# Triangular solves beside the input projection: the low part of the weight tiles moved from VectorE to GpSimd, with larger solve shares per slot and an earlier fetch for the state passes

## The chip, the cores and the metric

The kernel runs on 1 core of one Trainium2 chip. The metric is the device time of one execution in microseconds (us), the median of 3 runs. Engine names follow the profile: PE is TensorE's matmuls, PEld its weight loads, DVE is VectorE, ACT is ScalarE, POOL is GpSimd, SP is SyncE, which here only issues DMAs.

## What is computed

One layer of a bidirectional encoder over 1024 + 256 tokens. The input projection `u @ w_in` has 53 column tiles of 128, and its columns feed two branches: a gated delta rule in chunks of 64 tokens, run forward and backward, and attention with axial rotary positions. After them come a merge, an MLP and a gated per-layer embedding. The part that the change touches is the projection and, beside it, the triangular systems of the delta rule:

```python
proj = u @ w_in
...
a = jnp.where(strict, jnp.einsum("bhncd,bhnsd->bhncs", kb, k) * decay, 0.0)
sol = lax.linalg.triangular_solve(a + jnp.eye(DN_CHUNK, dtype=a.dtype), rhs,
                                  left_side=True, lower=True, unit_diagonal=True)
...
_, o = lax.scan(step, s0, xs)
```

There are 160 such 64 x 64 matrices for each direction (10 token tiles, 8 heads, 2 chunks), and the state passes (`lax.scan`) need the inverse of each.

## The kernel before, in words

The work runs in phases with a barrier between them: head (norm and transposes), projection (`phase_proj`), state passes (`phase_delta`), attention, tail. The change is in the projection.

**The projection's tiles.** Float32 products are made of split parts: each weight tile is rounded to a high part on ACT (`Ring.high`, L176) and the remainder, the low part, is one subtraction of 128x1024 elements (`Ring.low`, L185), on DVE. PE then does high*high, high*low and low*high in one accumulation (L714), and it starts tile t when the low part of t is there (`ring.split`). SP loads weight tile t + 2 (L169) when the low part of tile t is made. The 53 tiles come in the order `TILES_IN`; ten of them, at places 20, 22, 24, 36, 38, 40, 42, 44, 46 and 48, are attention heads ("rope" tiles), which I call head 36 and so on by their place. The others from place 19 on are plain: one activation and one store.

**A head's path.** When PE has finished head t, ACT copies and squares it (`rope_in`, L737, L738) and that frees the PSUM accumulator. SP swaps its halves by DMA (L525). In the next tile, t + 1, PE multiplies the squares by ones (L641, after the 5th of the tile's eight k steps) and waits there for the squares; ACT turns that into the root (L765, L782). DVE rotates it in slot t + 2 (`rotate`, L940 to L944), then ACT rounds it (`rope_high`, L818), DVE makes the remainder (`rope_low`, L949), and SP stores both parts (L531).

**The order of work.** Each engine has its own program, a loop over t written out by hand, and does its steps strictly in that order. ACT in turn t does: the front of tile t - 1, the high part of weight t + 1, the root of head t - 1, and last `rope_high` of head t - 2, which waits for DVE's rotate. DVE in slot t does: the low part of weight t + 1, rotate of head t - 2, this slot's share of the solves, `rope_low` of head t - 2.

**The solves.** 128 of a direction's 160 matrices are inverted first, one to a partition ("wide", 62 steps, `wide_step`), then the other 32, spread over 4 partitions each ("rest", 63 steps, `rest_step`). A step is two products (L964 or L984), a wait, two additions (L968 or L988), a wait; all operands lie in SBUF. `solve_shares` deals the steps to the slots from 25 on: each slot adds a room, a cost in ns, and takes steps while the room holds them. Between wide and rest stand two empty slots. There POOL stores the wide inverses to DRAM (L621), fetches unit rows (L622), waits for the store, and loads the rest matrices (L626). After the last rest step POOL stores their inverses (L630).

**The end of the phase.** In turn N_IN - 1 = 52 SP waits for the last heads' stores, loads the inputs of the first state pass (L1044 to L1048), waits for POOL's last store, loads the inverses (L1058), and only then stores the last gate tile (L500).

Of the kernel before, what the change touches and what calls it, by code (L numbers as in the profile page):

```python
# [37 lines left out]
CH = 64  # L38
SERIES = 8
NC_TILE = P // CH  # L40
SPLIT = 4
# [95 lines left out]
def sb(nc, ctx, name, shape, dt=F32):  # L137
    return ctx.enter_context(nc.sbuf_tensor(name, shape, dt))
# [191 lines left out]
def proj_tiles():  # L330

    order = [("ab", 0)] + [("qk", j) for j in range(2 * QKH)] + [("v", j) for j in range(VH)] + [("av", j) for j in range(AKV)]
    plain = [("z", j) for j in range(VH)] + [("gate", j) for j in range(2 * KT)]
    ropes_at = (20, 22, 24, 36, 38, 40, 42, 44, 46, 48)
    total = len(order) + len(plain) + len(ropes_at)
    while len(order) < total:
        if len(order) in ropes_at:
            order.append(("rope", ropes_at.index(len(order))))
        else:
            order.append(plain.pop(0))  # L340
    return order


TILES_IN = proj_tiles()
N_IN = len(TILES_IN)
DECAY_AT = 13
SOLVE_AT = 25


def proj_weight(w_in, t):  # L350
    kind, j = TILES_IN[t]
    c0 = {"ab": C_AB, "qk": C_Q, "v": C_V, "av": C_AV, "z": C_Z, "gate": C_GATE, "rope": C_AQ}[kind] + j * P
    return w_in[:, :, c0:c0 + P]
# [35 lines left out]
WIDE = P  # L389
REST = NT * VH * NC_TILE - WIDE  # L390
# [3 lines left out]
def solve_shares():  # L394

    cost = lambda elements: 4 * (elements + 120)
    wide = [cost((i + 1) * (CH - 2 - i)) for i in range(WIDE_STEPS)]
    rest = [cost((i // SPLIT + 1) * (CH - 1 - i)) for i in range(REST_STEPS)]
    shares, slot = {}, SOLVE_AT
    for name, costs in (("wide", wide), ("rest", rest)):  # L400
        done = room = 0
        while done < len(costs):
            room += 5800 if slot < N_IN + 2 and TILES_IN[slot - 2][0] == "rope" else 13600
            first = done
            while done < len(costs) and (room >= costs[done] or slot >= N_IN + 1):
                room -= costs[done]
                done += 1
            shares[slot] = shares.get(slot, []) + [(name, first, done)]
            slot += 1
        slot += 2  # L410
    return shares


SHARES = solve_shares()


def phase_proj(core, io, ct, ring, u_hi, u_lo, cols, w_in, dst, state_src):
# [11 lines left out]
    S = type("Sems", (), {n: core.sem(n) for n in names})  # L429
# [29 lines left out]
    with ExitStack() as c2:  # L459
# [4 lines left out]
        y, sq, r = big("y"), big("sq"), big("r")  # L464
# [15 lines left out]
        mats = [sb(nc, c2, f"solve_{d}", [P, CH, CH]) for d in range(2)]  # L480
        HALF_ROWS = (CH // SPLIT) * CH
        work = [sb(nc, c2, f"solve_work_{d}", [P, HALF_ROWS + 288]) for d in range(2)]
        rest = [t[:, 0:HALF_ROWS].rearrange("p (r c) -> p r c", c=CH) for t in work]
        flat = lambda ap: ap.rearrange("d n h p t -> d (n h p t)").rearrange("d (m r c) -> d m r c", r=CH, c=CH)
        a_all, u_all = flat(d_at), flat(d_u)
# [7 lines left out]
        with nc.Block() as block:  # L493
            @block.sync
            def _(e):
                def store_plain(t):
                    kind, j = TILES_IN[t]
                    n = plain.index(t)
                    acc_is_taken(e, t)
                    e.dma_start(d_z[j] if kind == "z" else d_gate[j], out[n % 2][:, :]).then_inc(out_stored[n % 2], 16)  # L500
# [6 lines left out]
                def store_turned(t):  # L507
                    kind, j = TILES_IN[t]
                    n = turned.index(t)
                    for c in range(3):  # L510
                        aux_is_taken(e, u_of("turn", t, c))
                    to = {"qk": d_qk, "v": d_v, "av": d_av}[kind]
                    e.dma_start(to[:, :, j * P:(j + 1) * P], tk[n % 2][:, :].rearrange("p (t c) -> p t c", c=P)).then_inc(turn_stored[n % 2], 16)
# [58 lines left out]
                for t in range(N_IN + 4):  # L572
                    if t + 2 < N_IN:
                        ring.load(e, t + 2, proj_weight(w_in, t + 2))
                    if t == 1:
                        e.dma_start(cos[:, :], io["c_cos"]).then_inc(S.tables_landed, 16)
                        e.dma_start(sin[:, :], io["c_sin"]).then_inc(S.tables_landed, 16)
                    if kind_of(t - 1) in ("z", "gate"):
                        store_plain(t - 1)
                    if kind_of(t - 1) == "rope":  # L580
                        swap_halves(t - 1)
                    if kind_of(t - 3) == "qk" and t - 3 in turned:
                        store_turned(t - 3)
                    if kind_of(t - 2) in ("v", "av"):
                        store_turned(t - 2)
                    if kind_of(t - 2) == "qk":
                        store_head(t - 2)
                    if t == 4:
                        store_rows()
                    if t == 5:  # L590
                        store_decay_rows()
                    if 0 <= t - DECAY_AT + 2 < NT:
                        load_scores(t - DECAY_AT + 2)
                    if 0 <= t - DECAY_AT < NT:
                        store_scores(t - DECAY_AT)
                    if kind_of(t - 2) == "rope":
                        store_rope(t - 2)
                    if t == N_IN - 1:
                        heads_are_stored(e)
                        load_state_inputs(e, 0, first, state_src, S.first_landed)  # L600
                        e.wait_ge(S.first_zeroed, 1)
                        e.wait_ge(S.u_stored, 32 + 32 * SPLIT)
                        load_state_inverses(e, 0, first[5], d_u, S.first_landed)
# [4 lines left out]
            @block.gpsimd  # L608
            def _(e):
                for i in range(NT):  # L610
                    z = i % 2
                    e.wait_ge(dc_landed[z], 80 * (i // 2) + 80)
                    e.wait_ge(S.ex_ready, i + 1)
                    e.tensor_tensor(exb[:, z], em[:, z], rf[:, z, :, 1, :], ALU.mult).then_inc(S.exb_ready, 1)
                for z in range(2):
                    e.wait_ge(dc_stored[z], 64 * (NT // 2))
                for d in range(2):
                    e.dma_start(mats[d][:, :, :], a_all[d, 0:WIDE]).then_inc(S.solve_landed, 16)
                e.wait_ge(S.wide_done, 1)
                for d in range(2):  # L620
                    e.dma_start(u_all[d, 0:WIDE], mats[d][:, :, :]).then_inc(S.u_stored, 16)  # L621
                    e.dma_start(rest[d], io["c_unit_rows"].rearrange("p (r c) -> p r c", c=CH)).then_inc(S.unit_landed, 16)  # L622
                e.wait_ge(S.u_stored, 32)
                for d in range(2):
                    for q in range(SPLIT):
                        e.dma_start(mats[d][q * REST:(q + 1) * REST, :, :], a_all[d, WIDE:]).then_inc(S.rest_landed, 16)  # L626
                e.wait_ge(S.rest_done, 1)
                for d in range(2):
                    for q in range(SPLIT):
                        e.dma_start(u_all[d, WIDE:].rearrange("m (r q) c -> q m r c", q=SPLIT)[q], rest[d][q * REST:(q + 1) * REST]).then_inc(S.u_stored, 16)  # L630
                e.wait_ge(S.u_stored, 32 + 32 * SPLIT)
# [220 lines left out]
            def _(e):  # L852
# [141 lines left out]
                def solve(t):  # L994
                    for name, first, last in SHARES.get(t, ()):
                        for i in range(first, last):
# [4 lines left out]

                for t in range(1, max(N_IN + 2, max(SHARES) + 1)):
                    if is_conv(t - 1):
                        taps(t - 1)
                    if t == 1:
                        soft_in()
                    if t + 1 < N_IN:
                        ring.low(e, t + 1)
                    if t == 1:
                        softplus()  # L1010
                    if t == 2:
                        take_sums()
                    if kind_of(t - 2) == "qk":
                        scale(t - 2)
                    if t == 3:
                        finish_cols()
                    if 0 <= t - DECAY_AT < NT:
                        scores(t - DECAY_AT)
                    if 0 <= t - DECAY_AT + 1 < NT:
                        exponents(t - DECAY_AT + 1)  # L1020
                    if kind_of(t - 2) == "rope":
                        rotate(t - 2)
                    solve(t)
                    if kind_of(t - 2) == "rope":
                        rope_low(t - 2)
# [1133 lines left out]
```

## Time and profile before

| what | value |
|---|---|
| median of 3 runs | 2984.56 us (2984.12 to 2986.53) |
| profiled execution, its own time | 2985.77 us |
| its span | 2984.0 us, mean granted clock 0.983 of full speed |
| PE busy | 2859.1 us, 96% of the span |
| DVE busy | 1532.9 us, 51% |
| POOL busy | 318.0 us, 11% |
| granted clock in 40 slices | 9 or more in 38 of them, 8 in the first, 7 in the 13th |
| projection, about | 60 to 891 us of the span |

A busy share is an average over the whole span, and the engines' loads differ greatly between the phases, so the views by time (windows, timeline) are read for the projection. The clock is given as a share of full speed: 1.00 is the level of 2.4 GHz and 0.50 that of 1.2 GHz. In the timeline a row gives start, duration, engine, line, operation, output<-input, and in brackets the idle time before it and what ended it; "xN" merges N like instructions, and the duration is then that of all of them.

### The profile page before, as it was taken

How to read it: one execution, taken by the hardware profiler on the slowest of the kernel's cores; microseconds unless marked ns; L12 is line 12 of the kernel's file. 1: busy time of each engine (PE TensorE's matmuls, PEld its weight loads, DVE VectorE, ACT ScalarE, POOL GpSimd, SP SyncE). 2: the span in 40 equal slices, each digit the busy share in tenths (PEclk: the TensorE clock that was granted, in tenths of full speed). 3: DMA queues.
4: the chain of work that ended last, by engine and by line, in shares of the span. 5: the costliest groups of instructions: out<-in, count | busy, mean ns of one | idle time of the engine just before them, and what ended most of it. 6: DMA issues, size and time to landing. Idle time of an engine off the chain costs nothing. (4 is left out here: it accounts for less than half of the span.)

```text
span 2984.0 us, 40618 instructions
## 1 busy us (share of the span) xinstructions
PE 2859.1 (96%) x17223; PEld 2428.1 (81%) x17223; DVE 1532.9 (51%) x2116; ACT 921.9 (31%) x1236; POOL 318.0 (11%) x418
## 2 busy tenths in 40 slices
PE   6999999999996999899989999999999999999998
PEld 5878888878776999788877788888888888888787
DVE  4556647997682444577743441334334434434732
ACT  4674443124421212344434321411111111111321
POOL 0000110000005666000012001100000000000200
PEclk8999999999997999999999999999999999999999
DMA  6136975226657664211045531111111111110221
GB/s 200 58 90 173 242 212 165 89 64 200 154 166 227 186 182 120 77 36 36 19 143 204 187 124 52 36 36 36 43 36 36 36 42 36 36 39 32 62 55 51
DMA packets 304499, 299.64 MB, mean 100 GB/s; under 512 B 53478, under 2 KB 258864, under 8 KB 303552
## 3 DMA queue, kind: packets, MB, share of 16 engines
q1 hardware_dynamic: 297824, 261.47, 29.5%
q0 software_dynamic: 6496, 35.59, 3.4%
q8 instruction: 137, 2.24, 0.3%
q14 instruction: 42, 0.34, 0.0%
HBM read 205.67 MB, written 84.79 MB: 97 GB/s over the span
## 5 line engine op out<-in xcount | busy, mean ns | idle before, releaser
L176 ACT ACTIVATE w_hi<-w_stage 128x1024 fp32r<-128x1024 f32 x149 | 157.2, 1056 | 951.3 <-PE psum L1695 929.3
L1695 PE MATMUL psum<-x_hi,w_hi 128*128 128x512 f32 (+1 forms) x1536 | 387.1, 360 | 7.8 <-issue 4.7
L1695 PE MATMUL psum<-x_lo,w_hi 128*128 128x512 f32 (+1 forms) x1536 | 384.1, 358 | 0.0
L1695 PE MATMUL psum<-x_hi,w_lo 128*128 128x512 f32 (+1 forms) x1536 | 383.1, 358 | 0.0
L714 PE MATMUL psum<-u_hi,w_hi 128*128 128x512 f32 (+1 forms) x1272 | 341.6, 377 | 18.6 <-DVE w_lo L185 11.1
L1978 DVE TENSOR_TENSOR tail_h<-tail_h,psum 128x1280 f32<-128x1280 f32 x136 | 202.0, 1486 | 248.8 <-PE psum L1695 248.7
L714 PE MATMUL psum<-u_lo,w_hi 128*128 128x512 f32 (+1 forms) x1272 | 319.0, 359 | 0.0
L714 PE MATMUL psum<-u_hi,w_lo 128*128 128x512 f32 (+1 forms) x1272 | 318.1, 358 | 0.0
L1695 PEld LDWEIGHTS psum<-x_hi,w_hi 128*128 128x128 f32 x1536 | 256.6, 188 | 54.3 <-issue 8.1
L1695 PEld LDWEIGHTS psum<-x_lo,w_hi 128*128 128x128 f32 x1536 | 256.0, 188 | 45.7
L1695 PEld LDWEIGHTS psum<-x_hi,w_lo 128*128 128x128 f32 x1536 | 255.4, 188 | 45.5
L714 PEld LDWEIGHTS psum<-u_hi,w_hi 128*128 128x128 f32 x1272 | 216.0, 190 | 73.0 <-issue 26.6
L185 DVE TENSOR_TENSOR w_lo<-w_stage,w_hi 128x1024 fp32r<-128x1024 f32 x149 | 189.4, 1272 | 107.1 <-ACT w_hi L176 106.6
L714 PEld LDWEIGHTS psum<-u_lo,w_hi 128*128 128x128 f32 x1272 | 212.2, 189 | 37.8
L714 PEld LDWEIGHTS psum<-u_hi,w_lo 128*128 128x128 f32 x1272 | 212.0, 189 | 37.9
L2019 DVE SCALAR_TENSOR_TENSOR tail_g<-psum,tail_t 128x1280 f32<-128x1280 f32 x32 | 47.7, 1492 | 315.6 <-PE psum L1695 300.7
L1695 PE MATMUL psum<-tail_mid_hi,w_hi 128*128 128x512 f32 (+1 forms) x768 | 193.0, 359 | 4.1 <-DVE tail_h L1978 4.1
L1695 PE MATMUL psum<-tail_mid_lo,w_hi 128*128 128x512 f32 (+1 forms) x768 | 191.3, 357 | 0.0
L1695 PE MATMUL psum<-tail_mid_hi,w_lo 128*128 128x512 f32 (+1 forms) x768 | 191.1, 357 | 0.0
L1695 PEld LDWEIGHTS psum<-tail_mid_hi,w_hi 128*128 128x128 f32 x768 | 127.2, 188 | 30.7 <-issue 9.0
L864 DVE SCALAR_TENSOR_TENSOR pj_y<-psum,par,pj_y 128x1022 f32<-128x1022 f32 (+3 forms) x128 | 107.0, 878 | 87.0 <-ACT pj_y L725 85.3
L1695 PEld LDWEIGHTS psum<-tail_mid_hi,w_lo 128*128 128x128 f32 x768 | 127.4, 188 | 22.6
(230 smaller groups left out, 3894.7 us busy)
## 6 DMA issues: line engine op xcount, KB each, us to landing
w_stage<-in_w_in_dram SPq DMA_DIRECT2D x53, 512.0 KB, 5.2
w_stage<-in_w_up_dram SPq DMA_DIRECT2D x32, 512.0 KB, 4.2
w_stage<-in_w_down_dram SPq DMA_DIRECT2D x32, 512.0 KB, 3.6
dc_rows<-rows_gc_beta SPq DMA_DIRECT2D x40, 256.0 KB, 6.0
gates<-pj_out SPq DMA_DIRECT2D x16, 640.0 KB, 4.2
at_q_in<-at_qk SPq DMA_DIRECT2D x8, 1280.0 KB, 5.8
dn_o<-st_ob SPq DMA_DIRECT2D x80, 128.0 KB, 2.1
tail_g<-gates SPq DMA_DIRECT2D x16, 640.0 KB, 5.9
```

The costliest lines, as they stand in the source:

```text
L176: e.activation(self.hi[:, J % 2, :] if out is None else out, src, ACT.Copy).then_inc(self.high_done, 1)
L185: e.tensor_tensor(lo, src, hi.bitcast(F32), ALU.subtract).then_inc(self.split, 1)
L714: ins = e.matmul(acc_chunk(core, t % 2, c), w[:, k, :], xs[:, k, n0:n1], start=(k == 0 and n == 0), stop=(k == KT - 1 and n == 2))
L864: ins = e.scalar_tensor_tensor(y[:, n0:n1], acc[:, n0 + o:n1 + o], tap, y[:, n0:n1], ALU.mult, ALU.add)
L1695: ins = e.matmul(acc_chunk(core, t % 2, c), wt[:, k, cols], x(k)[:, n0:n1], start=(k == 0 and n == 0), stop=(k == n_k - 1 and n == 2))
L1978: e.tensor_tensor(hT[:, o, :], hT[:, o, :], acc_all(core, t % 2), ALU.add).then_inc(S.acc_free, 1)
L2019: e.scalar_tensor_tensor(relu, acc_all(core, t % 2), 0.0, tmp[:, :], ALU.max, ALU.mult).then_inc(S.acc_free, 1)
```

## The change

It does three things. The low parts of weights 26 to 52 (`LOW_AT` = 26) are made by POOL instead of DVE: POOL's program, which was four steps of DMA with waits between them, becomes a loop over these weights, with the store of the wide inverses ahead of the low part of weight `WIDE_END` + 2 = 41 and the loads of the rest matrices behind it; DVE's slots from 25 on have no low part. The rooms of `solve_shares` grow from 5800 to 7000 in slots that rotate a head and from 13600 to 14900 in the others, so that wide takes slots 25 to 39 (before: 25 to 41) and rest slots 42 to 49 (before: 44 to 51). SP loads the inputs of the first state pass in turn 51 instead of 52, ahead of the stores of the last two gate tiles.

```diff
@@ solve_shares @@
-            room += 5800 if slot < N_IN + 2 and TILES_IN[slot - 2][0] == "rope" else 13600
+            room += 7000 if slot < N_IN + 2 and TILES_IN[slot - 2][0] == "rope" else 14900
@@
 SHARES = solve_shares()
+LOW_AT = SOLVE_AT + 1
+WIDE_END = max(slot for slot in SHARES if any(name == "wide" for name, _, _ in SHARES[slot]))
@@ phase_proj, SP @@
-                    if t == N_IN - 1:
+                    if t == N_IN - 2:
                         heads_are_stored(e)
                         load_state_inputs(e, 0, first, state_src, S.first_landed)
@@ phase_proj, POOL @@
-                e.wait_ge(S.wide_done, 1)
-                for d in range(2):
-                    e.dma_start(u_all[d, 0:WIDE], mats[d][:, :, :]).then_inc(S.u_stored, 16)
-                    e.dma_start(rest[d], io["c_unit_rows"].rearrange("p (r c) -> p r c", c=CH)).then_inc(S.unit_landed, 16)
-                e.wait_ge(S.u_stored, 32)
-                for d in range(2):
-                    for q in range(SPLIT):
-                        e.dma_start(mats[d][q * REST:(q + 1) * REST, :, :], a_all[d, WIDE:]).then_inc(S.rest_landed, 16)
+                e.wait_ge(ring.split, LOW_AT)
+                for J in range(LOW_AT, N_IN):
+                    if J == WIDE_END + 2:
+                        e.wait_ge(S.wide_done, 1)
+                        for d in range(2):
+                            e.dma_start(u_all[d, 0:WIDE], mats[d][:, :, :]).then_inc(S.u_stored, 16)
+                            e.dma_start(rest[d], io["c_unit_rows"].rearrange("p (r c) -> p r c", c=CH)).then_inc(S.unit_landed, 16)
+                    ring.low(e, J)
+                    if J == WIDE_END + 2:
+                        e.wait_ge(S.u_stored, 32)
+                        for d in range(2):
+                            for q in range(SPLIT):
+                                e.dma_start(mats[d][q * REST:(q + 1) * REST, :, :], a_all[d, WIDE:]).then_inc(S.rest_landed, 16)
                 e.wait_ge(S.rest_done, 1)
@@ phase_proj, DVE @@
-                    if t + 1 < N_IN:
+                    if t + 1 < min(LOW_AT, N_IN):
                         ring.low(e, t + 1)
```

How the order of instructions moves is read in two places. The first is POOL's program in the second half of the projection, before (`solve` and `solve_work` are the matrices and the rest rows, `dn_u` the stored inverses):

```order
L618 DMA solve<-dn_at 128x4096 [waits dc_stored1_90,dc_stored0_89]
L618 DMA solve<-dn_at 128x4096
L621 DMA dn_u<-solve 128x4096 [waits wide_done_70]
L622 DMA solve_work<-in_c_unit_rows_dram 128x1024
L621 DMA dn_u<-solve 128x4096
L622 DMA solve_work<-in_c_unit_rows_dram 128x1024
L626 DMA solve<-dn_at 32x4096 [waits u_stored_72]
L626 DMA solve<-dn_at 32x4096 x7
L630 DMA dn_u<-solve_work 512x1x64 [waits rest_done_71]
```

And the same stretch of POOL's program now (its lines are 2 to 7 further on):

```order
L185 TENSOR_TENSOR w_lo<-w_stage,w_hi 128x1024 [waits w_high_3,w_split_4]
L185 TENSOR_TENSOR w_lo<-w_stage,w_hi 128x1024 [waits w_high_3] x14
L626 DMA dn_u<-solve 128x4096 [waits wide_done_70]
L627 DMA solve_work<-in_c_unit_rows_dram 128x1024
L626 DMA dn_u<-solve 128x4096
L627 DMA solve_work<-in_c_unit_rows_dram 128x1024
L185 TENSOR_TENSOR w_lo<-w_stage,w_hi 128x1024 [waits w_high_3]
L633 DMA solve<-dn_at 32x4096 [waits u_stored_72]
L633 DMA solve<-dn_at 32x4096 x7
L185 TENSOR_TENSOR w_lo<-w_stage,w_hi 128x1024 [waits w_high_3] x11
L637 DMA dn_u<-solve_work 512x1x64 [waits rest_done_71]
```

Twenty-seven subtractions have come in: 15 ahead of the store of the wide inverses, one between that store and the loads of the rest matrices, and 11 ahead of the store of the rest inverses. The waits for `wide_done` and `u_stored` now have low parts queued behind them, and the last store is behind the low part of weight 52.

The second place is DVE's program around the rotate of head 36 (slot 38), before; the first product row here is the 48th of the 62 wide steps:

```order
L964 TENSOR_TENSOR solve_work<-solve 128x720 x2
L968 TENSOR_TENSOR solve<-solve,solve_work 128x48x15 x2
L185 TENSOR_TENSOR w_lo<-w_stage,w_hi 128x1024
L940 TENSOR_TENSOR pj_tk<-pj_tk,pj_sin 128x1280
L941 TENSOR_TENSOR pj_s<-pj_s,pj_cos 128x1280
L942 TENSOR_TENSOR pj_s<-pj_s,pj_tk 128x1280
L944 TENSOR_TENSOR pj_s<-pj_s,pj_r 128x1280
L964 TENSOR_TENSOR solve_work<-solve 128x686 x2
```

And now, where the row of 486 elements is the 54th step:

```order
L971 TENSOR_TENSOR solve_work<-solve 128x486 x2
L975 TENSOR_TENSOR solve<-solve,solve_work 128x54x9 x2
L947 TENSOR_TENSOR pj_tk<-pj_tk,pj_sin 128x1280
L948 TENSOR_TENSOR pj_s<-pj_s,pj_cos 128x1280
L949 TENSOR_TENSOR pj_s<-pj_s,pj_tk 128x1280
L951 TENSOR_TENSOR pj_s<-pj_s,pj_r 128x1280
L971 TENSOR_TENSOR solve_work<-solve 128x440 x2
```

Six more wide steps (686, 650, 612, 572, 530 and 486 elements, four instructions each) stand ahead of the rotate of head 36, and no low part does.

## Rows read from the trace of the kernel before

**Rows 1.** Window of 20 us: busy us (count) of PE, PEld, DVE, ACT, POOL; clock, DMA, GB/s.
```profile
560.00:580.00 20.00, 20.00 (x104) 16.98 (x103) 19.73 (x18) 3.45 (x4) 0.00 (x0) 1.00 0.28 85
```
**Rows 2.** PE's waits of 430 to 900 us, in total, times, longest.
```profile
PE psum L714 <- DVE w_lo L185: 11.1, 4, 6.1
```
**Rows 3.** A window just after the second longest of these waits, columns as in rows 1.
```profile
642.00:645.00 3.00, 3.00 (x11) 2.48 (x10) 2.93 (x4) 0.00 (x0) 0.00 (x0) 0.52 1.04 272
```
**Rows 4.** ACT's timeline around the end of head 38, and two later places.
```profile
675.83 1.28 ACT L818 ACTIVATE pj_y<-pj_s 128x1280 fp32r<-128x1280 f32 x1 [12.39 <-DVE pj_s L944]
...
678.22 1.22 ACT L738 ACTIVATE pj_sq<-psum 128x1280 f32<-128x1280 f32 x1
...
682.27 0.69 ACT L765 ACTIVATE pj_r<-psum,eps 128x512 f32<-128x512 f32 x1 [0.58 <-PE psum L641]
...
842.22 0.69 ACT L765 ACTIVATE pj_r<-psum,eps 128x512 f32<-128x512 f32 x1 [1.11 <-PE psum L641]
...
890.98 1.24 ACT L731 ACTIVATE pj_out<-psum 128x1280 f32<-128x1280 f32 x1 [12.83 <-PE psum L714]
```
**Rows 5.** POOL's timeline in the score stage: two of its ten products.
```profile
293.23 2.39 POOL L614 TENSOR_TENSOR dc_exb<-dc_em,dc_rows 128x1024 f32<-128x1024 f32 x1 [13.98 <-ACT dc_em L831]
...
373.60 2.42 POOL L614 TENSOR_TENSOR dc_exb<-dc_em,dc_rows 128x1024 f32<-128x1024 f32 x1 [12.56 <-ACT dc_em L831]
```
**Rows 6.** DVE's timeline: low parts beside POOL's products, and one in the solve stage.
```profile
278.24 2.10 DVE L185 TENSOR_TENSOR w_lo<-w_stage,w_hi 128x1024 fp32r<-128x1024 f32 x1
...
294.62 2.08 DVE L185 TENSOR_TENSOR w_lo<-w_stage,w_hi 128x1024 fp32r<-128x1024 f32 x1
...
372.54 1.23 DVE L185 TENSOR_TENSOR w_lo<-w_stage,w_hi 128x1024 fp32r<-128x1024 f32 x1 [6.42 <-ACT w_hi L176]
...
498.86 1.22 DVE L185 TENSOR_TENSOR w_lo<-w_stage,w_hi 128x1024 fp32r<-128x1024 f32 x1
500.00 1.41 DVE L964 TENSOR_TENSOR solve_work<-solve 128x572 f32<-128x572 f32 x2
```
**Rows 7.** DVE's timeline: end of head 36's rotate, three later wide steps.
```profile
674.30 1.49 DVE L944 TENSOR_TENSOR pj_s<-pj_s,pj_r 128x1280 f32<-128x1280 f32 x1
675.71 1.65 DVE L964 TENSOR_TENSOR solve_work<-solve 128x686 f32<-128x686 f32 x2
...
696.13 1.14 DVE L964 TENSOR_TENSOR solve_work<-solve 128x440 f32<-128x440 f32 x2
...
718.15 0.46 DVE L968 TENSOR_TENSOR solve<-solve,solve_work 128x62 f32<-128x62 f32 x2
```
**Rows 8.** POOL's DMA issues (timeline); last, landing of the solve's DMAs (tile view).
```profile
718.90 0.54 POOL L621 DMA_DIRECT2D dn_u<-solve  x1 [280.78 <-DVE solve L968]
...
736.80 3.90 POOL L626 DMA_DIRECT2D solve<-dn_at  x8 [15.80 <-DMA dn_u<-solve]
888.35 5.13 POOL L630 DMA_DIRECT2D dn_u<-solve_work  x8 [147.65 <-DVE solve_work L988]
...
DMA to landing us min/median/max: 8.7/16.0/23.8
```
**Rows 9.** DVE's timeline: first rest product, the 51st of 63, last addition.
```profile
775.17 0.35 DVE L984 TENSOR_TENSOR solve_work<-solve_work,solve 128x63 f32<-128x63 f32 x2
...
875.90 0.58 DVE L984 TENSOR_TENSOR solve_work<-solve_work,solve 128x169 f32<-128x169 f32 x2
...
887.78 0.28 DVE L988 TENSOR_TENSOR solve_work<-solve_work 128x16 f32<-128x16 f32 x2
```
**Rows 10.** SP's and PE's timeline at the end of the phase.
```profile
899.60 0.62 SPq L500 DMA_DIRECT2D gates<-pj_out  x1
905.15 0.33 SPq L1044 DMA_DIRECT2D st_in_k<-dn_qk  x1
...
910.15 2.05 PE L1181 MATMUL psum<-first_u_b,st_knb 128*128 128x128 f32 x8 [19.20 <-POOL st_qd L1276]
```

## The prediction

> **What bounds the kernel now.** The change lies in the projection, so I read the views by time and not the shares of the page. In the windows of the solve stage PE and DVE are both full: PE 20.00 of 20 us, DVE 19.73 [rows 1]. PE is the wanted bound. DVE's queue is the second, and it reaches PE in two ways. One is direct: the low part stands in DVE's queue behind a solve share, and PE waited 11.1 us in four waits for it, the longest 6.1 us [rows 2]; that longest began with a weight load stuck behind the loads of the rest matrices. After the second longest the granted clock was 0.52 for 3 us, the level of 1.2 GHz instead of 2.4 [rows 3], so a long wait costs about 1.5 us on top. The other way is longer and is the one to follow. ACT must round head 36 (L818) before it may take head 38 out of PSUM, and it sat idle 12.39 us until DVE's rotate let it [rows 4]. It then had the squares of head 38 ready at 678.22 + 1.22 = 679.4 us, and PE's products with ones came out at 682.27 [rows 4]. So the slack between DVE's solve queue and PE is 2 to 3 us at a head. Whatever delays a rotate by more delays PE.
>
> **The cost of the low part on POOL.** The subtraction leaves DVE's queue, where it took 1.22 us, 1.14 to the next instruction's start [rows 6]. On POOL a product of the same 128x1024 elements, two operands in SBUF, took 2.39 us [rows 5]. POOL is nearly empty there, and ACT makes the high part early in the tile, so 2.4 us instead of 1.2 reach PE as nothing: the cover is the rest of a tile of 14.1 us (at the last one, ACT's wait of 12.83 and its own 1.24 [rows 4]). But the rows show a second cost. When DVE's low part began at 294.62, POOL's product had been running since 293.23, and the low part took 2.08 us instead of 1.23, ending at 296.70, just 1.08 after POOL's end at 295.62 [rows 5, 6]. DVE stood still until POOL was done. That happened in five of POOL's ten products, the first beside the low part at 278.24, always with 2.08 to 2.10 us [rows 6]. The other way round, POOL's product that began at 373.60, while DVE's low part ran until 373.77, took 2.42 [rows 5, 6].
>
> So a DVE instruction ready when POOL starts loses 2.39 + 1.08 - 1.23 = 2.24 us; where POOL first waits for a running one, about 0.05 less. I take 2.2. The trace shows this only for L185 and no solve step beside POOL, so the price for a solve step lies between 0 and 2.24 us per low part. I take the upper end because solve steps, like L185, are two-operand instructions with both operands in SBUF. Against the 1.14 saved, each low part then costs DVE 1.06 us more than now.
>
> The Trainium skill has a rule for this on its page "SBUF — State Buffer", section "Who interferes with whom": a VectorE instruction with two SBUF inputs and a GpSimd instruction that reads SBUF share one read interface, and the second to issue blocks fully until the first ends. By this rule every low part would block the solves, and the sum is the 3021 us below; by a price of 0, which the rows alone leave open, it is 2977, the first rival. The rows on L185 agree with it (2.08 instead of 1.23 us).
>
> **DVE up to head 36.** Rotate of head 36 now ends at 674.30 + 1.49 = 675.8 [rows 7]. Added ahead of it: six wide steps, which took 696.13 - 675.71 = 20.4 with a remainder (1.4) and a low part (1.1) among them, so 17.9 us [rows 7]; and 14 low parts (26 to 39) at 1.06, 14.8 us. It ends at 708.5. From there ACT takes 679.4 - 675.8 = 3.6 to the squares of head 38, 712.1, and PE's ones follow by 1 (before, PE came 2.8 later by itself). PE is at 713.1 where it was at 682.3: **30.8 us behind**, though it arrives there earlier by itself, with no low part to wait for.
>
> **DVE to the end of the solves.** From the 440-element step to the end of wide were 718.61 - 696.13 = 22.5 us [rows 7], with head 38's rotate (four like L944, 5.9) and two low parts (2.3), which are now elsewhere; a blocked 2.2 comes in. Wide ends at 708.5 + 16.5 = 725.0, before 718.6. Behind it nothing gets shorter: the store took 736.80 - 718.90 = 17.9, the loads 3.9 to issue and up to 23.8 to land [rows 8], 45.6 in all; the first rest product came 775.17 - 718.61 = 56.6 after wide's end [rows 9]. Between these ends I take 53, since head 40's swap queues beside the same loads. Rest starts at 778.0. It took 888.06 - 775.17 = 112.9 with seven low parts in it [rows 9]; seven at 1.06 more make 120.3, end 898.3.
>
> **From there to PE's end.** The last rotate that PE feels, head 46, now stands ahead of the 51st rest step: 888.06 - 875.90 = 12.2 of steps [rows 9], 1.4 of remainder and two blocks, 18.0, so it ends at 880.3; ACT 3.6, ones 1: 885.0. In the trace that point is 842.22, and the last tile ends at 890.98, 48.8 later [rows 4]. The last tile now ends at 933.8, **42.8 us later**. The two slots won by larger shares do not help, because they were bought with a later rotate. PE's waits for low parts (11.1 and some 3 of clock) are gone, but they lie inside this chain.
>
> **The end of the phase.** PE idled 19.20 us there: the rest inverses left at 888.35 [rows 8], SP took them up again and only then stored the last gate, at 899.60; the next phase began 5.55 after that store and PE 5.0 later [rows 10]. Now the solves end some 35 us ahead of PE. POOL's store stands behind the low part of weight 52, made when tile 51 begins, some 28 us ahead of the end; with 5.1 to issue [rows 8] there are over 20 left to land and to be reloaded. What is left is 1.3 of ACT, 5.6 and 5.0, so 12.0: a gain of 7.2, and none at worst, if the inputs are late again. I take 6.5. The load moved to turn 51 only reorders SP's queue; the two gate stores behind it are waited for by nothing but the end.
>
> **Sum.** +42.8 - 6.5 = +36.3 on the profiled execution's 2985.8 gives 3022.1; the median lies 1.2 below that execution, so **3021 us**.
>
> **Rivals.**
> 1. *The solves run undisturbed beside POOL*, with no port shared by these instructions. Then each low part saves 1.14: rotate 36 ends at 675.8 + 17.9 - 16.0 = 677.7, wide at 692.0, rest runs 745.0 to 849.9, and by the same steps PE ends at 889.7, 1.3 earlier; with the 6.5, 2977 us: faster. It decides where a low part costs DVE less than 0.4 us (the sum moves 44 us over a price of 2.2, and 8 of them lead back to no change). For it: only L185 is seen blocked. Against it: five of five. 0.10.
> 2. *Half the block*: POOL mostly works in DVE's waits between products and additions, and a low part costs DVE what it cost before. Rotate 36 ends at 693.7, wide at 709.2, rest at 875.1, PE at 912.6, 21.7 later: 3000 us. For it: a solve step has two waits in it. Against it: they are below 0.1 us and POOL needs 2.39. 0.14.
> 3. *VectorE always goes first* and POOL gets in only when DVE's queue stops, at rotate 36 near 693. PE would wait from tile 26 on, some 200 us. Against it: POOL's 2.42 at 373.60. 0.03.
>
> **How the numbers follow.** My forecast has 0.73. Its own ends: rest starting after 45.6 (-7) and a tenth of the blocks missed (-3), 3011; PE's end not cheaper (+6.5), rest after 56.6 (+4), clock after three new long waits (+5) and weight loads late behind the stores of the inverses, 3045. With rival 2 the range is 2996 to 3045; it leaves out rival 1, rival 3 and tails of the others. What a measurement can tell here is about 0.2%, 6 us: faster is most of rival 1, 0.09; within it 0.02; slower 0.89.
>
> **What would show it.** After the change: L185 on POOL, 27 times, near 2.4 us; solve instructions of about a microsecond that take 3 wherever a low part runs; ACT's wait at L818 for head 36 growing from 12 to over 40 us, and PE waiting some 35 us at its ones for head 38 (L641), with a clock of 0.50 behind it; wide's end near 725; PE's idle time at the phase's end near 12. I am wrong if solve rows keep their durations beside POOL, or if PE passes the ones of head 38 before 690.

## The result, and the profile after

The changed kernel takes **3026.48 us** (median of 4 runs, 3022.39 to 3029.71) against 2984.97 us (median of 4, 2984.12 to 2986.53): a ratio of **1.0138**, 95% interval 1.012 to 1.0155. It is slower by 41.5 us. The forecast was 3021.0, with a range of 2996 to 3045. The profiled execution took 3022.39 us, the fastest of the four, so the readings below account for 3022.39 - 2985.77 = 36.6 us of the 41.5; the other 5 us belong to the spread between its runs and no row stands for them.

The cause is in two timelines of the solve stage, laid side by side: POOL's low parts, and the solve steps of DVE at the same time.

```profile
594.94 3.47 POOL L185 TENSOR_TENSOR w_lo<-w_stage,w_hi 128x1024 fp32r<-128x1024 f32 x1 [11.44 <-ACT w_hi L176]
623.10 2.63 POOL L185 TENSOR_TENSOR w_lo<-w_stage,w_hi 128x1024 fp32r<-128x1024 f32 x1 [10.98 <-ACT w_hi L176]
```
```profile
593.85 2.29 DVE L971 TENSOR_TENSOR solve_work<-solve 128x992 f32<-128x992 f32 x2
596.18 4.38 DVE L975 TENSOR_TENSOR solve<-solve,solve_work 128x992 f32<-128x992 f32 x2
600.59 2.30 DVE L971 TENSOR_TENSOR solve_work<-solve 128x992 f32<-128x992 f32 x2
...
623.51 4.34 DVE L975 TENSOR_TENSOR solve<-solve,solve_work 128x972 f32<-128x972 f32 x2
627.88 2.23 DVE L971 TENSOR_TENSOR solve_work<-solve 128x962 f32<-128x962 f32 x2
```

A pair of additions that takes 2.29 us alone takes 4.38 when POOL's low part falls into it, 2.1 more. POOL's own 3.47 and 2.63 us hold a wait too: with DVE idle it takes 2.38 (at 743.90). At all 14 low parts ahead of head 36's rotate one pair of DVE is longer in this way.

Then the rotate of head 36 (the counterpart of [rows 7]), ACT behind it ([rows 4]) and PE, in their timelines:

```profile
703.63 1.49 DVE L951 TENSOR_TENSOR pj_s<-pj_s,pj_r 128x1280 f32<-128x1280 f32 x1
...
721.09 0.46 DVE L975 TENSOR_TENSOR solve<-solve,solve_work 128x62 f32<-128x62 f32 x2
...
777.88 0.35 DVE L991 TENSOR_TENSOR solve_work<-solve_work,solve 128x63 f32<-128x63 f32 x2
...
897.80 0.27 DVE L995 TENSOR_TENSOR solve_work<-solve_work 128x16 f32<-128x16 f32 x2
```
```profile
705.16 1.27 ACT L825 ACTIVATE pj_y<-pj_s 128x1280 fp32r<-128x1280 f32 x1 [49.17 <-DVE pj_s L951]
...
707.55 1.23 ACT L745 ACTIVATE pj_sq<-psum 128x1280 f32<-128x1280 f32 x1
...
711.03 0.69 ACT L772 ACTIVATE pj_r<-psum,eps 128x512 f32<-128x512 f32 x1
...
888.35 0.69 ACT L772 ACTIVATE pj_r<-psum,eps 128x512 f32<-128x512 f32 x1
...
937.71 1.24 ACT L738 ACTIVATE pj_out<-psum 128x1280 f32<-128x1280 f32 x1 [12.83 <-PE psum L721]
```
```profile
708.92 2.04 PE L648 MATMUL psum<-pj_sq,tri 128*128 128x512 f32 x2 [34.99 <-ACT pj_sq L745]
```

ACT sat idle for 49.17 us before it could round head 36, where it was 12.39, and PE stood at its ones for head 38 for 34.99 us. The windows around that place (busy us of PE, PEld, DVE, ACT, POOL; clock, DMA, GB/s) show PE with nothing to do while DVE is full, and the clock afterwards:

```profile
680.00:700.00 20.00, 0.00 (x0) 0.00 (x0) 19.55 (x27) 0.00 (x0) 0.00 (x0) 0.50 0.00 0
706.00:712.00 6.00, 3.08 (x6) 1.89 (x7) 5.86 (x9) 5.69 (x6) 2.20 (x1) 0.50 0.00 0
```

At 0.50 the two ones took 2.04 us. PE's waits of the whole run (in us: total, times, longest) put the loss there, and name what is left at the end of the phase and for the weight behind the rest loads:

```profile
PE psum L648 <- ACT pj_sq L745: 43.6, 4, 35.0
PE psum L1188 <- POOL st_qd L1283: 10.7, 1, 10.7
PE psum L721 <- POOL w_lo L185: 9.4, 1, 9.4
```

The last is the longest wait of [rows 2], 6.1 us, in another form: the low part no longer stands in DVE's queue, but a weight, here 43, still lands behind the rest loads (ACT took it up at 768.68 after a wait of 16.0 us). The three shorter waits of [rows 2] are gone.

At the end of the phase POOL and SP did this (the counterpart of [rows 8, 10]):

```profile
913.76 2.40 POOL L185 TENSOR_TENSOR w_lo<-w_stage,w_hi 128x1024 fp32r<-128x1024 f32 x1 [9.60 <-ACT w_hi L176]
916.10 5.13 POOL L637 DMA_DIRECT2D dn_u<-solve_work  x8
```
```profile
929.76 3.76 SPq L1065 DMA_DIRECT2D first_u_b<-dn_u  x4
933.57 5.72 SPq L502 DMA_DIRECT2D gates<-pj_out  x2
943.39 0.33 SPq L1051 DMA_DIRECT2D st_in_k<-dn_qk  x1
```

The solves were done at 897.80 + 0.27 = 898.1, and the store of their inverses waited 18 us behind low part 52 in POOL's queue.

### The profile page after: what moved, and what is told of

Read it like the earlier page. It is cut to its first block and busy times, and to the rows that moved or that the text cites. A ratio compares the mean times of both kernels' runs of the same rounds, so it can differ in the third digit from the quotient of the medians.

```text
span 3020.6 us, 40607 instructions
## 1 busy us (share of the span) xinstructions
PE 2861.3 (95%) x17223; PEld 2428.4 (80%) x17223; DVE 1550.5 (51%) x2089; ACT 922.8 (31%) x1236; POOL 389.7 (13%) x445
## 3 DMA queue, kind: packets, MB, share of 16 engines
q8 instruction: 137, 2.24, 0.3%
## 5 line engine op out<-in xcount | busy, mean ns | idle before, releaser
L185 DVE TENSOR_TENSOR w_lo<-w_stage,w_hi 128x1024 fp32r<-128x1024 f32 x122 | 156.5, 1283 | 67.9 <-ACT w_hi L176 67.9
```

Of the source, the lines that this page charges most:

```text
L185: e.tensor_tensor(lo, src, hi.bitcast(F32), ALU.subtract).then_inc(self.split, 1)
```

## The experiments

**Theory A**: two causes that add up. The larger shares put six wide steps ahead of the rotate that PE feels, and each low part on POOL stops a solve step for about as long as POOL's own instruction. **Theory B**: one of them alone. The first two runs each make one half of the change.

**1. The shares alone.**
```
-            room += 5800 if slot < N_IN + 2 and TILES_IN[slot - 2][0] == "rope" else 13600
+            room += 7000 if slot < N_IN + 2 and TILES_IN[slot - 2][0] == "rope" else 14900
```


> The kernel before with nothing but the larger rooms (7000 and 14900); low parts stay on VectorE, the state inputs stay at the last tile. Theory A (two causes that add: the shares put six wide steps, 17.9 us, ahead of head 36's rotate, and each low part on POOL blocks a solve step for some 2.1 us): rotate of head 36 ends at 675.8 + 17.9 = 693.7, PE passes the ones of head 38 at some 698 (before 682.3), wide ends near 709, rest runs from 762 to 766 on until some 877, rotate of head 46 ends near 861; the last tile ends 16 to 24 us later, the idle time at the phase's end falls from 19.2 to some 12: 3000 us, 2993 to 3006. Theory B (the low parts alone cost the time, larger shares only bring the rest solve forward): PE is not later at head 38, the end of the phase gains 7: 2978 us.

Measured 3004.36 us against 2985.69, ratio 1.0065 (1.0048 to 1.0081). The rotate of head 36 ended at 692.5, the last tile 25.4 us later than before, and PE's idle time at the phase's end was 12.84:

```profile
691.04 1.49 DVE L944 TENSOR_TENSOR pj_s<-pj_s,pj_r 128x1280 f32<-128x1280 f32 x1
```
```profile
929.17 2.05 PE L1181 MATMUL psum<-first_u_b,st_knb 128*128 128x128 f32 x8 [12.84 <-POOL st_qd L1276]
```

Theory A's numbers hold but for the last tile, which was expected 16 to 24 us later. The delay reached PE in another way than in the full change: in ten waits of 28.2 us together for a low part behind a longer share, not in one wait at a head.

**2. The low parts alone.** The changed kernel, but:
```
-            room += 7000 if slot < N_IN + 2 and TILES_IN[slot - 2][0] == "rope" else 14900
+            room += 5800 if slot < N_IN + 2 and TILES_IN[slot - 2][0] == "rope" else 13600
-                    if t == N_IN - 2:
+                    if t == N_IN - 1:
```


> The changed kernel with the rooms of before (5800 and 13600) and the state inputs at the last tile again; only the low parts stay on POOL. Theory A: each low part costs VectorE 1.0 us more than now; 14 of them ahead of head 36's rotate put its end at some 690 (675.8 + 14), wide ends at some 734, rest runs from some 790 to 910, rotate of head 46 ends some 19 us later than before; the last tile ends 17 to 19 us later and the idle time at the end of the phase is some 22 us: 3005 us, 2998 to 3012. Theory B' (the shares alone cost the time and POOL's low parts are as good as free): each saves 1.14, rotate 36 ends near 660, PE is not later, 2980 us or less.

Measured 3008.76 us, ratio 1.0076 (1.0061 to 1.0091). PE stood 16.6 us at the ones of head 38, the last tile came 16.5 us later, and since the solves now ended at 909.7, PE idled 23.64 us at the end of the phase:

```profile
686.83 1.27 ACT L825 ACTIVATE pj_y<-pj_s 128x1280 fp32r<-128x1280 f32 x1 [30.73 <-DVE pj_s L951]
```
```profile
931.13 2.05 PE L1188 MATMUL psum<-first_u_b,st_knb 128*128 128x128 f32 x8 [23.64 <-POOL st_qd L1283]
```

Theory B falls both ways. The two halves cost 18.7 and 23.1 us, together 41.8, and the whole 41.5. That they add up so closely is partly luck: the last tile's delays are 25.4 and 16.5, together 41.9, against 46.7 in the whole, and PE's idle time at the end changes by -6.36 and +4.44, together -1.9, against -8.5. The two differences cancel for the most part.

**3. and 4. What in POOL's instruction stops DVE?** The changed kernel, with POOL's subtraction exchanged for one that writes the same 128x1024 elements and reads nothing, or reads one operand. Both leave the low parts' subtraction out. Run 3:
```
-                    ring.low(e, J)
+                    e.wait_ge(ring.high_done, J + 1)
+                    e.memset(ring.lo[:, J % 2, :].bitcast(F32), 0.0).then_inc(ring.split, 1)
```
Run 4, in place of the last line:
```
+                    e.tensor_copy(ring.lo[:, J % 2, :], ring.stage[:, J % 2, :]).then_inc(ring.split, 1)
```


> The changed kernel, but GpSimd fills the low part of the tiles 26 to 52 with zeros instead of subtracting: an instruction that writes 128x1024 elements and reads nothing (the low parts of these weights are left out of the product). Theory A with the block on the reads of SBUF: no solve step is longer beside POOL, the low part has left VectorE for nothing, rotate 36 ends at 677.7, wide at 692, the last tile some 1 us earlier than before, the end of the phase gains 6.5: 2977 us, 2970 to 2985. Rival (any work of POOL on SBUF stops VectorE, or the delay is not from POOL but from the shares and the transfers): solve steps beside POOL keep their 2 us extra or the time stays above 3010.

> The changed kernel, but GpSimd copies the weight into the low part instead of subtracting: one operand read from SBUF instead of two, same 128x1024 elements (the subtraction is left out). Theory A with a block for the whole length of any GpSimd instruction that reads SBUF: solve steps beside it are longer by about the copy's own duration; with 20 us of the total for each us of it (44 over 2.2), a copy as long as the subtraction (2.4 us) gives 3021 again and one of half its length some 2998. Rival (only GpSimd instructions with two operands block): solve steps keep their durations, 2977 us.

Measured 2978.70 us, ratio 0.9974 (0.9964 to 0.9983), for the instruction that only writes, and 2995.41 us, 1.0038 (1.0023 to 1.0053), for the copy. The timelines of POOL and DVE show why, first with the write:

```profile
622.42 0.96 POOL L629 MEMSET w_lo<- 128x1024 f32 x1 [13.13 <-ACT w_hi L176]
```
```profile
619.67 2.11 DVE L972 TENSOR_TENSOR solve_work<-solve 128x902 f32<-128x902 f32 x2
621.82 2.11 DVE L976 TENSOR_TENSOR solve<-solve,solve_work 128x902 f32<-128x902 f32 x2
```

The additions that run while POOL writes take 2.11 us, as the products ahead of them do. With the copy:

```profile
609.97 1.12 POOL L629 CAST w_lo<-w_stage 128x1024 fp32r<-128x1024 f32 x1 [12.31 <-ACT w_hi L176]
```
```profile
607.94 2.25 DVE L976 TENSOR_TENSOR solve<-solve,solve_work 128x972 f32<-128x972 f32 x2
610.23 2.95 DVE L972 TENSOR_TENSOR solve_work<-solve 128x962 f32<-128x962 f32 x2
613.21 2.23 DVE L976 TENSOR_TENSOR solve<-solve,solve_work 128x962 f32<-128x962 f32 x2
```

Here the pair that meets POOL takes 2.95 instead of some 2.23. Between these kernels only POOL's instruction differs, so the end of head 36's rotate prices it, with 14 low parts ahead of it: 675.0 with the write, 686.3 with the copy, 705.1 with the subtraction. (Their first solve steps began within 0.4 us of each other, at 468.39 to 468.81.) That is 0.81 us for each copy and 2.15 us for each subtraction. With DVE idle the copy takes 1.04 us, the subtraction 2.38 and the write 0.95. So the price of the two that read is their own length less 0.23 us, and the write, hardly shorter than the copy, costs nothing: POOL's being busy is not the cause. Copy and subtraction differ in operands as well as in length, and no run separates the two. By the Trainium skill, page "SBUF — State Buffer", section "Who interferes with whom", a VectorE instruction with two SBUF inputs contends with a GpSimd one that reads SBUF and not with one that only writes it. The three kernels agree with both halves (0.81 and 2.15 us for the reads, solve pairs of unchanged 2.11 us beside the write).

The write also shows what the whole change would be worth if the low part cost DVE nothing: 7 us, nearly all of it at the phase's end, where PE idled 11.42 us instead of 19.20 [rows 10].

**5. and 6. The early fetch**, alone on the kernel before, and taken back in the changed one:
```
-                    if t == N_IN - 1:
+                    if t == N_IN - 2:
```


> The kernel before with nothing but the state inputs fetched at the last tile but one. The prediction's step: that only reorders SP's queue, because what ends the phase is the rest inverses' store (issued from 888.35 us, landed by 896.86) and the gate store behind the inverses (899.60): 2985 us, 2982 to 2988. Rival (the fetch is what shortens the end of the phase, by the 8.5 us measured there): 2977 us, PE idle some 11 instead of 19.2 us there.

> The changed kernel with the state inputs at the last tile again, as in the kernel before. Theory: the gain at the phase's end comes from the solves ending some 40 us ahead of PE, so it stays to within 2 us (idle time of PE at the end 10.7 to 13): 3027 us, 3022 to 3032. Rival (the early fetch brought it): idle time 19, 3035 us.

Measured 2987.41 us, ratio 1.0009 (1.0001 to 1.0018), and 3029.36 us, ratio 1.015 (1.0136 to 1.0164). PE's idle time at the end in both:

```profile
PE psum L1181 <- POOL st_qd L1276: 20.9, 1, 20.9
```
```profile
PE psum L1188 <- POOL st_qd L1283: 13.2, 1, 13.2
```

Alone the early fetch brings nothing, if anything 2 us more (an idle time of 20.9 us instead of 19.2): this fits the prediction's step that the inverses are what is late. In the changed kernel, where the solves end long before PE, it is worth 13.2 - 10.7 = 2.5 us of that idle time, within the spread of the totals.

**7. to 10. Is there a better version?** The kernel before waits 6.1 us for weight 45, issued 0.3 us behind the rest loads, and 19.2 at the end. Run 7 makes POOL wait for the weight; run 8 adds a faster end; run 9 takes away what kept SP from issuing the weight earlier; run 10 adds the gate's part of run 8.
```
 run 7, POOL, ahead of the rest loads
+                e.wait_ge(ring.landed[45 % 2], 16 * (45 // 2) + 16)
 run 8, SP: half of the inverses' store and, a turn later, behind the last gate's store, their loads
+                        e.wait_ge(S.rest_done, 1)
+                        store_rest(e, 0, S.half_stored)
+                    if t == N_IN:
 run 9, SP, just behind the weight's load
+                    if kind_of(t - 3) == "rope":
+                        store_rope(t - 3)
...
-                    if kind_of(t - 2) == "rope":
-                        store_rope(t - 2)
 run 10, run 9 and
+                    if t == N_IN:
                         e.wait_ge(S.first_zeroed, 1)
```


> The kernel before, and POOL starts the loads of the rest matrices only when weight 45 has landed (its load was issued 0.3 us behind them and landed some 29 us later). Theory: PE's wait of 6.1 us for the low part of 45 goes, and the stretch at half the clock behind it (some 1.5 us); the rest matrices land some 5 us later, still ahead of head 42's rotate, so the rest solve starts no later than 775: 2977 us, 2974 to 2981. Rival (the transfers are only pushed on: the rest matrices land behind the rotate, or weight 46 is late in place of 45): 2985 us, 2982 to 2988.

> The kernel of the run before this one, and at the end of the phase the rest inverses go out by two queues (half by SP, half by POOL) and the last gate is stored ahead of the loads of the inverses instead of behind them. Theory: the stores are issued in 2.5 instead of 5.1 us and the gate leaves when ACT has it: PE's idle time at the end falls from 19.2 by 3 to 5 us: 2973 us, 2969 to 2978. Rival (the landing of the inverses decides alone, whatever the order of issue): as the run before.

> The kernel before, with each head's store behind the next weight load in SP's queue instead of ahead of it. In the kernel before weight 45 was issued at 737.08, 0.3 us behind the rest loads, because SP waited for head 40's low part (until 736.1) with the store in front. Theory (what bounds the end is the chain wide, store, reload, rest; PE's wait for 45 lies beside it): weight 45 leaves near 727 and lands ahead of the rest loads, whose own start does not move (736.8); head 42's rotate is over by some 766, the rest solve starts when the matrices have landed, some 765 to 768 instead of 775, and ends some 7 to 9 us earlier; PE loses its 6.1 us wait and 1.5 us of clock: 2977 us, 2974 to 2981. Rival (the rest matrices land at 775 whatever is ahead of them, as they did when POOL waited for the weight): PE gains its wait and gives it back at the phase's end, 2985 us, 2982 to 2988.

> The kernel of the run before this one, with the last gate stored ahead of the loads of the inverses. Theory: the next phase begins when the inverses have landed and not behind the gate, 1 to 2 us earlier: 2975.5 us, 2972 to 2980. Rival: the same time as the run before, because the inverses' landing ends the phase either way.

Run 7: 2983.88 us, ratio 0.9994 (0.9985 to 1.0003); its rival was right. The wait of 6.1 us is gone, but the weight took until 750.20 to land, the rest loads left 13.4 us later than in [rows 8] and now landed last: the rest solve waited 11.26 us for them and began 0.7 us earlier than before. PE then waited 1.9 us for the next weight's low part, ended its last tile 2.6 us earlier than before (888.37 against 890.98), and lost 1.8 of these at the phase's end:

```profile
750.20 3.91 POOL L627 DMA_DIRECT2D solve<-dn_at  x8 [28.19 <-DMA w_stage<-in_w_in_dram]
```
```profile
774.49 0.36 DVE L985 TENSOR_TENSOR solve_work<-solve_work,solve 128x63 f32<-128x63 f32 x2 [11.26 <-DMA solve<-dn_at]
```
```profile
909.31 2.04 PE L1182 MATMUL psum<-first_u_b,st_knb 128*128 128x128 f32 x8 [20.98 <-POOL st_qd L1277]
```

Run 8: 2985.18 us, ratio 1.0004 (0.9995 to 1.0013), no gain; PE idled 21.2 us at the end. SP needed 4.81 us to issue its four stores, POOL 2.57 for the other four, so two queues were hardly quicker than one. Run 9: 2982.29 us against 2986.64, ratio 0.9986 (0.9977 to 0.9995), faster than both kernels, but by a seventh of a per cent, less than the 0.2% that the prediction holds measurable, and not by the 8 us expected:

```profile
727.01 0.38 SPq L169 DMA_DIRECT2D w_stage<-in_w_in_dram  x1
```
```profile
760.14 1.06 ACT L176 ACTIVATE w_hi<-w_stage 128x1024 fp32r<-128x1024 f32 x1 [5.11 <-DMA w_stage<-in_w_in_dram]
```
```profile
766.59 1.49 DVE L940 TENSOR_TENSOR pj_tk<-pj_tk,pj_sin 128x1280 f32<-128x1280 f32 x1 [4.13 <-DMA pj_tk<-pj_s]
...
772.46 0.35 DVE L984 TENSOR_TENSOR solve_work<-solve_work,solve 128x63 f32<-128x63 f32 x2
```

The weight left at 727.01 and still took 33 us to land, not ahead of the rest loads as expected but among them: 7 us earlier than before, in time for PE. The swap of head 42 landed behind the rest loads, so the rotate began at 766.59 and the rest solve 2.7 us earlier instead of 7 to 9. PE waited 2.4 us at the next ones in return. Run 10: 2984.50 us, ratio 0.9990 (0.9981 to 0.9999), no better than run 9. Its gate left 4.9 us earlier, at 891.82, but then the inverses were loaded only 11.3 us after the solves' end instead of 8.6: the two transfers ran together, and that one delays the other is a reading, not a test. Around the rest loads the view by windows does show a limit: in the kernel before, the DMA engines were busy for at least 0.96 of every 5 us from 720 to 770. What runs 7 and 9 moved ahead there made another transfer late.

## Why the prediction was right

- **The price of a low part.** Taken at 2.2 us from five instructions of another line; measured 2.15. The choice of the upper end between 0 and 2.24 was the decisive one. Runs 3 and 4 bear out POOL's side of it: what reads stops DVE, what only writes does not. DVE's side, the two operands in SBUF that I gave as the reason, was varied in no run. The kernel before has rows that fit it: in the state passes DVE's L1217 takes one matrix and a column of scalars from SBUF and the other matrix from PSUM. Four of them take 1.12 us beside POOL's products, which read SBUF, and the same when POOL is done:

```profile
994.70 1.12 DVE L1217 SCALAR_TENSOR_TENSOR st_state<-st_state,st_in_decay,psum 128x128 f32<-128x128 f32 x4 [2.55 <-PE psum L1170]
...
1206.28 1.12 DVE L1217 SCALAR_TENSOR_TENSOR st_state<-st_state,first_decay,psum 128x128 f32<-128x128 f32 x4 [2.55 <-PE psum L1170]
```
```profile
994.28 0.61 POOL L1275 TENSOR_TENSOR st_kd<-st_in_k,cols 128x256 f32<-128x256 f32 x1
994.85 0.73 POOL L1276 TENSOR_TENSOR st_qd<-st_in_qT,st_in_decay 128x256 f32<-128x256 f32 x1
```

- **Head 36.** Forecast 708.5, measured 705.1. The six steps took the 17.9 us forecast (681.31 to 699.18 in the changed kernel). Mis-sized was the first of the 14 low parts: on DVE it also waited for ACT, so moving it saved some 3 us and not 1.14, and the solves began that much earlier. PE behind it: 28.8 us late at 711.03, forecast 30.8. From the first solve step to the end of head 36's rotate it is 221.4 us in run 1 (13 low parts on DVE; the first lies ahead of that step), 206.6 in run 3 and 236.4 in the changed kernel (14 on POOL): 1.14 us for each on DVE and 2.13 for each on POOL, if the write costs nothing. The first solve step, before and after:

```profile
471.88 0.36 DVE L964 TENSOR_TENSOR solve_work<-solve 128x62 f32<-128x62 f32 x2
```
```profile
468.69 0.36 DVE L971 TENSOR_TENSOR solve_work<-solve 128x62 f32<-128x62 f32 x2
```

- **Wide and rest.** Wide ended at 721.6 (725.0), and the first rest product came at 777.88 (778.0): two errors that cancel, since behind wide's end it took 56.3 us and not 53. DVE waited 33 us for head 40's swap, which landed behind the rest loads: the delay that I had named, larger than I took it. The rest solve ended at 898.1 (898.3).
- **From there to PE's end.** The step that was off by most: the last tile ended 46.7 us later, not 42.8. Head 46's rotate came at 882.4 instead of 880.3; ACT took the ones up at 888.35, 2.3 behind the squares' end and not 1, because it makes a high part and loads a table in between (my 1 us counted PE alone); and PE's next ones came 0.6 later than before.
- **The end of the phase.** Idle time 10.7 us; the working gave 12.0 and I took a gain of 6.5, where 8.5 was measured. That the fetch only reorders SP's queue held for run 5; in the changed kernel it brings some 2.5 us (run 6), about the 2 by which I was low.
- **PE's waits for low parts "are gone"** was wrong in the letter: 9.4 us were left at weight 43. They lie ahead of the rest solve that sets the end, and PE waited three more times at the ones behind them, 8.6 us in all; so I take it that the sum did not feel them.
- **The sum**: +46.7 - 8.5 = +38.2 by rows, +36.6 on the profiled execution, +36.3 forecast. That the last two agree to 0.3 us is luck: the last tile came 3.9 us later than forecast, the gain at the phase's end was 2.0 larger, and 1.6 us were won back in later phases, for which no row stands here. The mechanism, a stop of some 2.2 us at each low part that reaches PE at head 38, is what the rows show. Rival 1 (2977) is what run 3 gave when the reads were gone, 2978.70; rivals 2 and 3 did not occur.

## What to carry to other kernels

Before an operation is moved to an idle engine, look in the trace for a place where that engine and the busy one already work side by side, and price the move by what the busy one loses there. Here 1.14 us were taken off VectorE's queue and 2.15 put on it. When a wait is removed, look for the chain that runs beside it: more than half of the 6 us of run 7 came back, at the next weight and at the end of the phase, which the store, the reload and the rest solve set.

## What the runs showed of the hardware

- The stop works both ways. From the product that took 2.42 us beside a low part [rows 5] I had read POOL's own wait as small; its subtraction took up to 3.47 us where it began while a solve step ran, against 2.34 for the shortest.
- In the kernel before, a 512 KB weight load issued 0.3 us behind 4 MB of loads from POOL's queue (737.08 against 736.80) was taken up by ACT at 767.08, 30 us later. Issuing it ahead of them did not make it quicker: 1.2 us ahead, in the changed kernel, it took 30 us (738.59 to 768.68), and 9 us ahead, in run 9, 33 us. Where POOL held its loads back (run 7) it took 10 us (740.32 to 750.20).
